# Ordering of loads, banks and slices at the start of the first feed-forward

### What does this kernel compute?

```python
D_MODEL, D_FF, SEQ, DEC_SEQ, DEPTH = 1024, 2816, 2048, 16, 2

def rmsnorm(x, g):
    xf = x.astype(jnp.float32)
    y = xf * lax.rsqrt(jnp.mean(xf * xf, axis=-1, keepdims=True) + EPS)
    return y.astype(x.dtype) * g

def swiglu(h, wg, wu, wd):
    return (jax.nn.silu(h @ wg) * (h @ wu)) @ wd

def run_trunk(x, prm, ...):
    for l in range(DEPTH):
        x = x + 0.5 * swiglu(rmsnorm(x, prm['ffn1_g'][l]), prm['ffn1_wg'][l], prm['ffn1_wu'][l], prm['ffn1_wd'][l])
        h = rmsnorm(x, prm['mix_g'][l])
        y = even_mixer(h, ...) if l % 2 == 0 else odd_mixer(h, ...)
        x = x + y
        x = x + 0.5 * swiglu(rmsnorm(x, prm['ffn2_g'][l]), prm['ffn2_wg'][l], prm['ffn2_wu'][l], prm['ffn2_wd'][l])
    return rmsnorm(x, prm['final_g'])
```

### Which lines change?

- SyncE asks for x tile t only when chunk 4 of tile t - 1 has landed. GpSimd asks for slice 0 at once, for slice 1 when chunk 3 of x tile 0 has landed, for slice 2 at chunk 3 of tile 1, for slice 3 at chunk 3 of tile 3.
- TensorE has a new opening, `ffn_start`, of five pairs. (0, 0) alternates gate and up by chunk. (0, 1) and the gate of (1, 1) are taken together by chunk, in banks 4, 5 and 7; the up of (1, 1) comes behind the gate of (2, 0). Then `FIRST` goes on with (2, 1) and the tiles 2 to 4.
- ScalarE squares all of tiles 0, 1 and 2; GpSimd keeps two chunks of tiles 3 and 4. The sums of squares of tiles 2 to 4 stand at other places of TensorE's order.
- VectorE normalises tile 1 before any product, tile 2 behind the product of (2, 0), tile 3 by halves behind (1, 2) and (2, 2), tile 4 behind (2, 3). Before, tile t + 1 stood by halves behind (0, t) and (1, t).

```diff
--- before.py
+++ after.py
@@ -227,19 +227,29 @@
     return jobs
 
 
-FIRST = 3
+FIRST = [(0, 0), (1, 0), (0, 1), (1, 1), (2, 0), (2, 1)] + [(fl, t) for t in (2, 3, 4) for fl in range(3)]
 EARLY = 2
 
 
 def ffn_steps(i):
 
-    steps = [("gu", 0, fl, t) for t in range(5) for fl in range(FIRST)] if i == 0 else []
+    steps = [("gu", 0, fl, t) for fl, t in FIRST] if i == 0 else []
     for kind, gi, fl in ffn_jobs():
         if kind == "down":
             steps.append((kind, gi, None, None))
-        elif i > 0 or gi > 0 or fl >= FIRST:
+        elif i > 0 or gi > 0 or fl > 2:
             steps += [(kind, gi, fl, t) for t in range(5)]
     return steps
+
+
+NORMED_BEHIND = {(2, 0): (2, 0, 8), (1, 2): (3, 0, 4), (2, 2): (3, 4, 8), (2, 3): (4, 0, 8)}
+
+
+def gu_banks(i, n):
+
+    if i == 0 and n in (2, 3):
+        return ((4, 5), (7, 3))[n - 2]
+    return n % 2, 2 + n % 2
 
 
 def weight_items():
@@ -631,10 +641,59 @@
                 count["gu"] += 1
                 take(b, ("sg", i, f, t))
                 proj(b, w[:, 0], t, xn, [0, 2, 3, 5][i] if f == 0 else None).then_inc(*sig(f"ps{b}", "gate", i, f, t))
-                if f == i == 0 and t < 4:
-                    norm_tile(0, t + 1)
+                if (i, f, t) == (0, 1, 3):
+                    norm_tile(0, 4)
                 take(2 + b, ("h", i, f, t))
                 proj(2 + b, w[:, 1], t, xn).then_inc(*sig(f"ps{2 + b}", "up", i, f, t))
+                if (i, f, t) == (0, 0, 2):
+                    norm_tile(0, 3)
+
+            def ffn_start():
+                w = [wA(("wgu", 0, f)) for f in range(3)]
+
+                pe.wait_ge(*of("load", "wgu", 0, 0))
+                take(0, ("sg", 0, 0, 0))
+                take(2, ("h", 0, 0, 0))
+                t0, n = TT[0]
+                for c in range(DC):
+                    pe.wait_ge(*of("xn", 0, 0, c))
+                    gate = mm(PS[0][:, :n], w[0][:, 0, c, :], xn[:, c, t0:t0 + n], c == 0, c == DC - 1)
+                    if c == DC - 1:
+                        gate.then_inc(*sig("ps0", "gate", 0, 0, 0))
+                    up = mm(PS[2][:, :n], w[0][:, 1, c, :], xn[:, c, t0:t0 + n], c == 0, c == DC - 1)
+                up.then_inc(*sig("ps2", "up", 0, 0, 0))
+
+                pe.wait_ge(*of("load", "wgu", 0, 1))
+                take(1, ("sg", 0, 1, 0))
+                proj(1, w[1][:, 0], 0, xn).then_inc(*sig("ps1", "gate", 0, 1, 0))
+                take(3, ("h", 0, 1, 0))
+                proj(3, w[1][:, 1], 0, xn).then_inc(*sig("ps3", "up", 0, 1, 0))
+                norm_tile(0, 1)
+
+                take(4, ("sg", 0, 0, 1))
+                take(5, ("h", 0, 0, 1))
+                take(7, ("sg", 0, 1, 1))
+                t0, n = TT[1]
+                for c in range(DC):
+                    pe.wait_ge(*of("xn", 0, 1, c))
+                    gate = mm(PS[4][:, :n], w[0][:, 0, c, :], xn[:, c, t0:t0 + n], c == 0, c == DC - 1)
+                    if c == DC - 1:
+                        gate.then_inc(*sig("ps4", "gate", 0, 0, 1))
+                    up = mm(PS[5][:, :n], w[0][:, 1, c, :], xn[:, c, t0:t0 + n], c == 0, c == DC - 1)
+                    if c == DC - 1:
+                        up.then_inc(*sig("ps5", "up", 0, 0, 1))
+                    second = mm(PS[7][:, :n], w[1][:, 0, c, :], xn[:, c, t0:t0 + n], c == 0, c == DC - 1)
+                second.then_inc(*sig("ps7", "gate", 0, 1, 1))
+
+                pe.wait_ge(*of("load", "wgu", 0, 2))
+                take(0, ("sg", 0, 2, 0))
+                proj(0, w[2][:, 0], 0, xn).then_inc(*sig("ps0", "gate", 0, 2, 0))
+                take(3, ("h", 0, 1, 1))
+                proj(3, w[1][:, 1], 1, xn).then_inc(*sig("ps3", "up", 0, 1, 1))
+                norm_tile(0, 2)
+                take(2, ("h", 0, 2, 0))
+                proj(2, w[2][:, 1], 0, xn).then_inc(*sig("ps2", "up", 0, 2, 0))
+                count["gu"] = 5
 
             def ffn_first(i):
                 for kind, gi, fl, t in ffn_steps(i)[:EARLY]:
@@ -652,7 +711,9 @@
                                  hT[gi % 2][:, fl, t0:t0 + n], fl == 0, fl == G - 1)
                     ins.then_inc(*sig(f"ps{b}", "y", i, gi, c, t))
 
-                for kind, gi, fl, t in ffn_steps(i)[EARLY if i > 0 else 0:]:
+                if i == 0:
+                    ffn_start()
+                for kind, gi, fl, t in ffn_steps(i)[EARLY if i > 0 else 5:]:
                     if kind == "gu":
                         gu(i, gi, fl, t)
                         continue
@@ -1119,15 +1180,24 @@
                     f = GROUPS[gi][0] + fl
                     m = TT[t][1]
                     b = n % 2
+                    if i == 0 and n == 2:
+                        norm_squares(0, 2, x_loaded, range(5))
                     act.wait_ge(*of("gate", i, f, t))
                     if n >= 2:
                         gi2, fl2, t2 = jobs[n - 2]
                         act.wait_ge(*of("h", i, GROUPS[gi2][0] + fl2, t2))
-                    act.activation(out=sg[b][:, :m], in_=PS[b][:, :m], func=AF.Silu).then_inc(*sig("sg", "sg", i, f, t))
-                    if i == f == 0 and t < 4:
-                        norm_rstd(0, t + 1)
-                    if i == 0 and f == FIRST - 1 and t < 3:
-                        norm_squares(0, t + 2, x_loaded, range(6))
+                    act.activation(out=sg[b][:, :m], in_=PS[gu_banks(i, n)[0]][:, :m], func=AF.Silu).then_inc(*sig("sg", "sg", i, f, t))
+                    if i == 0:
+                        if (f, t) == (1, 1):
+                            norm_squares(0, 2, x_loaded, range(5, 8))
+                        elif (f, t) == (2, 0):
+                            norm_rstd(0, 2)
+                        elif (f, t) == (0, 2):
+                            norm_rstd(0, 3)
+                        elif (f, t) == (1, 3):
+                            norm_rstd(0, 4)
+                        elif (f, t) in ((2, 1), (2, 2)):
+                            norm_squares(0, t + 2, x_loaded, range(6))
 
             def ffn(i):
                 ffn_silus(i, EARLY if i > 0 else 0, 5 * NF)
@@ -1360,9 +1430,10 @@
                 norm_rstd(5, 2)
                 tail(5, x_ready, lambda: ffn_first(3), 3)
 
-            norm_squares(0, 0, x_loaded, range(6))
+            norm_squares(0, 0, x_loaded)
             norm_rstd(0, 0)
-            norm_squares(0, 1, x_loaded, range(6))
+            norm_squares(0, 1, x_loaded)
+            norm_rstd(0, 1)
             ffn(0)
             even_conv()
             even_attn()
@@ -1421,7 +1492,7 @@
                 b = n % 2
                 dve.wait_ge(*of("up", i, f, t))
                 dve.wait_ge(*of("sg", i, f, t))
-                dve.tensor_tensor(out=hT[gi % 2][:, fl, t0:t0 + m], in0=PS[2 + b][:, :m], in1=sg[b][:, :m],
+                dve.tensor_tensor(out=hT[gi % 2][:, fl, t0:t0 + m], in0=PS[gu_banks(i, n)[1]][:, :m], in1=sg[b][:, :m],
                                   op=ALU.mult).then_inc(*sig("h", "h", i, f, t))
 
             def ffn_first(i):
@@ -1446,9 +1517,10 @@
                         f = GROUPS[gi][0] + fl
                         ffn_product(i, n, gi, fl, t)
                         n += 1
-                        if i == 0 and f < 2 and t < 4:
-                            for c in range(4 * f, 4 * f + 4):
-                                norm_part(0, t + 1, c)
+                        if i == 0 and (f, t) in NORMED_BEHIND:
+                            nt, lo, hi = NORMED_BEHIND[f, t]
+                            for c in range(lo, hi):
+                                norm_part(0, nt, c)
                     elif gi < len(GROUPS) - 1:
                         for c in range(DC):
                             for t in range(5):
@@ -1878,6 +1950,8 @@
             dve.wait_ge(*of("load pv"))
             for c in range(DC):
                 norm_part(0, 0, c)
+            for c in range(DC):
+                norm_part(0, 1, c)
             ffn(0)
             even_conv()
             even_attn()
@@ -1994,7 +2068,7 @@
                     pool.tensor_tensor(out=SQ8[0][:, c, :n], in0=xT[:, c, t0:t0 + n], in1=xT[:, c, t0:t0 + n],
                                        op=ALU.mult).then_inc(*sig("const", "sq", 0, t, c))
 
-            load(0, 2)
+            load(0, 1)
             pool.memset(sumB_f[:], 0.0).then_inc(*sig("const", "const", 0))
             pool.wait_ge(*of("const", 0))
             pool.affine_select(out=sumB_f[:], in_=sumB_f[:], compare_op=ALU.not_equal, fill=1.0, base=0,
@@ -2011,12 +2085,11 @@
             pool.affine_select(out=maskneg[:], in_=maskneg[:], compare_op=ALU.is_ge, fill=NEG, base=0,
                                pattern=[[1, 128]], channel_multiplier=-1).then_inc(*sig("const", "const", 7))
 
-            squares(0)
-            load(2, 3)
-            squares(1)
-            load(3, 4)
-            for t in (2, 3, 4):
-                squares(t)
+            for t in range(1, 4):
+                pool.wait_ge(*of(*x_loaded(3, t - 1 if t < 3 else 3)))
```

(5 more changed lines are left out.)

### What did one profiled run look like?

One profiled execution on the slowest core, in us unless ns is written; L12 is line 12 of the kernel. 1 busy time (PEld: TensorE's weight loads), 2 busy tenths in 40 slices (PEclk: granted clock), 3 DMA queues, 4 the chain that ended last, 5 costly groups with the idle time before them and its releaser, 6 DMA issues.

```text
span 2639.7 us, 46699 instructions; the slowest of 8 cores (2633.7 to 2639.7 us)
## 1 busy us (share of the span) xinstructions
PE 2571.1 (97%) x15779; PEld 1441.0 (55%) x15779; DVE 1222.8 (46%) x2232; ACT 755.1 (29%) x1427; POOL 297.9 (11%) x472
## 2 busy tenths in 40 slices
PE   6999999998999999999999999999999999999997
PEld 3555555555555455555555555555555555555554
DVE  3333242756877653424234442424476762423426
ACT  5111102323777843010113301011352451011013
POOL 2321201023122000000000000000001410000000
PEclk9999999999999999999999999999999999999999
DMA  6523314334135304040321213032273733132123
GB/s 162 93 48 55 65 22 70 104 47 82 32 71 100 62 17 69 17 65 9 60 41 25 45 25 57 17 60 41 75 187 66 184 73 54 23 57 37 25 33 129
DMA packets 112655, 165.09 MB, mean 63 GB/s; under 512 B 44496, under 2 KB 81904, under 8 KB 111536
## 3 DMA queue, kind: packets, MB, share of 16 engines
q0 software_dynamic: 51568, 95.19, 23.2%
q1 hardware_dynamic: 59712, 65.20, 8.0%
q10 hardware_dynamic: 1152, 1.70, 0.2%
HBM read 208.78 MB, written 39.15 MB: 94 GB/s over the span
## 4 chain that ended last, share of the span: by engine, by line
PE 91%; DVE 3%; issue 2%; ACT 2%; DMA 1%; POOL 1%; SPq 1%; DVEq 0%; ACTq 0%; POOLq 0%
PE ps L597 91%; DVE arena L1393 1%; DMA xT<-xT_in 1%; SPq L2172 0%; POOL arena L1937 0%; ACT arena L1216 0%; DMA vv<-arena 0%; DVE arena L1694 0%; ACT xT L1194 0%; DMA yT<-arena 0%; DVE arena L1629 0%; DVE arena L1676 0%; ACT arena L1229 0%; ACT L1101 0%; ACT L1261 0%
## 5 line engine op out<-in xcount | busy, mean ns | idle before, releaser
L597 PE MATMUL ps<-arena,poolA 128*128 128x416 bf16 (+1 forms) x8480 | 1510.8, 339 | 10.7 <-DVE arena L1601 3.3
L597 PEld LDWEIGHTS ps<-arena,poolA 128*128 128x128 bf16 x8480 | 828.2, 98 | 667.2 <-issue 25.9
L597 PE MATMUL ps<-arena,poolB 128*128 128x416 bf16 (+2 forms) x4128 | 722.7, 333 | 0.6 <-issue 0.2
L1424 DVE TENSOR_TENSOR arena<-ps,arena 128x416 bf16<-128x416 f32 (+1 forms) x440 | 258.3, 588 | 933.5 <-PE ps L597 931.5
L1126 ACT ACTIVATE arena<-ps 128x416 bf16<-128x416 f32 (+1 forms) x440 | 226.3, 515 | 1400.6 <-PE ps L597 1391.9
L597 PEld LDWEIGHTS ps<-arena,poolB 128*128 128x128 bf16 x4128 | 394.2, 98 | 315.1 <-issue 10.3
L1441 DVE SCALAR_TENSOR_TENSOR xT<-ps,xT 128x416 f32<-128x416 f32 (+1 forms) x640 | 376.0, 588 | 206.7 <-PE ps L597 206.3
L1986 POOL DMA_DIRECT2D poolA<-wgu x88 | 48.1, 547 | 1532.2 <-PE ps L597 1531.3
L597 PE MATMUL ps<-xT 128*128 128x128 bf16 (+3 forms) x848 | 191.6, 303 | 12.8 <-ACT arena L1216 3.5
L1629 DVE TENSOR_REDUCE arena<-ps 128x1 f32<-128x512 f32 (+2 forms) x320 | 181.0, 605 | 43.7 <-PE ps L597 40.2
L1393 DVE SCALAR_TENSOR_TENSOR arena<-xT,pv_sb,arena 128x416 bf16<-128x416 f32 (+3 forms) x280 | 171.3, 644 | 46.8 <-ACT arena L1103 43.3
(11 more groups left out here) (159 smaller groups left out, 861.7 us busy)
## 6 DMA issues: line engine op xcount, KB each, us to landing
poolA<-wgu POOLq DMA_DIRECT2D x88, 512.0 KB, 6.3
poolB<-wd POOLq DMA_DIRECT2D x88, 256.0 KB, 10.4
xT<-xT_in SPq DMA_DIRECT2D x32, 208.0 KB, 12.7
yT<-arena SPq DMA_DIRECT2D x32, 208.0 KB, 1.9
xT<-x_even SPq DMA_DIRECT2D x6, 1032.0 KB, 7.1
toeplitz<-arena SPq DMA_DIRECT2D x32, 160.0 KB, 6.4
poolA<-ewa POOLq DMA_DIRECT2D x10, 512.0 KB, 6.4
xT<-toeplitz SPq DMA_DIRECT2D x4, 1280.0 KB, 21.2
```

Source lines behind the costliest of these rows:

```text
L597: return pe.matmul(out, lhsT=lhsT, rhs=rhs, start=start, stop=stop, skip_group_check=True)
L1424: dve.tensor_tensor(out=hT[gi % 2][:, fl, t0:t0 + m], in0=PS[2 + b][:, :m], in1=sg[b][:, :m], op=ALU.mult).then_inc(*sig("h", "h", i, f, t))
```

### How fast was the old version?

| | |
|---|---|
| time, median of 3 | 2643.85 us (lowest 2642.93) |
| profiled execution, its own time | 2641.28 us |
| its span, slowest core (3) | 2639.7 us |
| spans of the 8 cores | 2633.7 to 2639.7 us |
| TensorE busy | 2571.1 us, 97% |
| VectorE / ScalarE / GpSimd busy | 46% / 29% / 11% |
| granted clock of TensorE | 0.995 to 0.997 |

### Faster or slower?

Change in run time: +0.37%.

| | before | after |
|---|---|---|
| time, median of the runs | 2642.62 us | 2651.76 us |
| ratio of after to before | | 1.0037, 95% interval 1.0028 to 1.0046 |
| profiled execution, slowest core (3 in both) | 2639.7 us | 2651.1 us |
| spans of the 8 cores | 2633.7 to 2639.7 us | 2643.9 to 2651.1 us |
| granted clock of TensorE, by core | 0.995 to 0.997 | 0.992 to 0.994 |

The medians are 9.1 us apart. The ratio makes 9.8 us of it, as it leaves out the executions in which some cores showed a lower granted clock. The kernel after is slower, by far less than 2%, and outside the range that was forecast. The forecast was 2644 us, no change.

A forecast was written before the change was run, and what follows sets the result against it. Where the change acts, TensorE waits for data at the start; all else is bound by TensorE. A 7.3 us win there is given back by 7.3 us of losses at tiles 2 to 4: 2644.0 us, range 2639.0 to 2649.0.

The forecast's parts named there:

- The start: TensorE's opening until 32.1 us: 72 matmuls done where before had 30, so 42 x 0.174, 7.3 us won.
- The losses, in kind: Later tiles' normalisation moves behind later products on VectorE, so TensorE gets chunks of tiles 2, 3 and 4 late.
- the failed step: Size of the losses at tiles 2, 3 and 4: about 1.6, 1.7 and 4.0 us, together 7.3 us.
- The sum: Losses from 0.59 us a product and 2.34 us per four chunks; tile 4's last chunk 5.4 us later, gate needs 1.4.
- All else shifts along: Everything beyond the start and the losses at tiles 2 to 4 is bound by TensorE and only moves in time.
- The way to slower: First tile's transfer limited by a low starting rate, landing at 17 us: about 3.5 us of win gone, 2647.5 us.

### Why was the prediction wrong?

The main cause of the outcome: in the change VectorE writes the normalised chunks of tiles 3 and 4 behind products that run only once TensorE has ended the tile before, so TensorE stands still at the head of each tile and then works at half clock. With VectorE's order alone moved to earlier products, the stretch from the product of (2, 1) to that of (2, 4) fell from 40.6 to 31.1 us (27.3 us before the change), and the time from 2651.76 to 2645.01 us. With the order of tiles 3 and 4 put back on all three engines it fell to 28.8 us and the time to 2642.01 us.

1. **The start.** The forecast was that tile 0 lands at 13.5 us, the first gate starts at 17.0 us, and 7.3 us are won. ScalarE's last wait for it ended at 13.0 us (its last chunk was squared from 14.6 us on), the first gate started at 17.93 us, and TensorE ended (2, 1) 7.1 us ahead on the slowest core (42.2 against 49.3 us). The size of the win held, in part by luck. The kernel after was later than forecast on the way (the first normalised chunk of tile 1 was there at 29.2 us, not 27.5), and the kernel before was slower than the forecast's 0.178 us a matmul just there: up to 33.6 us its matmuls followed each other at 0.35 us. Either kernel has done 120 matmuls when it ends (2, 1). With the 72 and 30 of them that the forecast counted by 32.1 us, and 0.174 us for each one left, the ends would be 40.5 us after and 47.8 us before; they came 1.7 and 1.5 us later, and the misses cancel.

   The loads were not enough by themselves. With the loads alone asked for in turn, in the old kernel, the first gate came 3 us forward, the product of (2, 1) only 0.8 us, and the time was 2641.87 us, the same as before within its interval. That the win needs the new opening, which does more work per landed tile, is likely but not shown, as the opening with the old loads was not tried.

2. **The losses, in kind.** The forecast named VectorE's order as the loss and put it at tiles 2, 3 and 4. That was right. For tiles 3 and 4 the run with only that order moved shows it; tile 2's order was never put back, and its loss is read from the trace alone.

3. **The losses, in size: the failed step.** The sum had 1.6, 1.7 and 4.0 us for tiles 2, 3 and 4, 7.3 us together, and so gave the whole win back and no more. (By its own terms tile 2 is 5.4 less 2.8 less 1.4, so 1.2 us, and tile 3 is 3.0 less 1.4, so 1.6 us; that is not what failed.) From TensorE's ends of (2, 1), (2, 2), (2, 3) and (2, 4) in both traces of core 3 (before 49.3, 59.0, 68.8, 77.0; after 42.2, 56.7, 72.7, 88.0) each tile took 4.8, 6.2 and about 7.1 us longer, 18.1 together (7.1 ahead turned into 11.0 behind). The difference has these parts:

   - *The clock.* The sum went by 0.174 us a matmul throughout. Behind each of the three waits, in which TensorE got one chunk's matmul in 0.56 us, the granted clock was 0.50 to 0.55, the 1.2 GHz level, and matmuls followed each other at 0.347 us. By their number (8, 14 and 14, counted from the trace to within one or two) that is 1.4, 2.4 and 2.4 us. The forecast put this term at nothing. Kept active by added matmuls, TensorE held 1.00 through the same waits, and the stretch between the two products became 3.5 us shorter, though the whole time fell by 1.1 us only, from 2651.76 to 2650.66 us, within the intervals. So between 3.5 us (measured, with the added matmuls' own cost) and 6.2 us (counted in the trace) of the stretch belong to the clock. The page "TensorE: Matmul & The Clock Gate" of the Trainium skill, section "What's actually happening", has the slower clock as the resting state, which activity lifts. By that, waits at VectorE's pace cost twice, and the trace agrees: 0.54, 0.55 and 0.50 behind the three waits.
   - *ScalarE's queue.* Tile 3's first four chunks stand behind the product of (1, 2), which waits for its Silu, which stands on ScalarE behind Ln, Exp and two table loads of 1.28 us. VectorE sat idle for 5.56 us and began on that product at 56.22 us, 0.5 us before TensorE had ended the tile. The forecast counted four chunks behind (2, 2); all eight came late, and 2.1 us more were lost. At tile 4 the product of (2, 3) waited for its Silu in the same way, which makes up the remaining 0.7 us.
   - *VectorE beside GpSimd.* Tile 2's eight chunks took 5.88 us where the sum had 4.68, with GpSimd squaring two chunks of tile 3 at the same time. That is 1.2 us of the 1.8 us that tile 2 cost over the sum and the clock. Of the rest, 0.5 us is VectorE's wait for ScalarE's root, which the sum left out.

   The parts add up to 6.2 + 2.8 + 1.8 = 10.8 us, the difference of 18.1 and 7.3. They are read from one trace of one core; of the three, experiments took apart only the clock.

4. **All else shifts along.** That held: from the product of (2, 4) to the end, 2559.6 us before and 2560.6 us after, medians of the cores.

5. **The way to slower** that was named, a late landing of tile 0 (2647.5 us), is not what happened. The real one was inside the forecast already, as a term of less than half its size.

### What carries over to other kernels?

When an engine in order feeds TensorE, list for each operand which instruction stands ahead of it and what that one waits for in turn; here a chunk behind a product, behind a Silu, behind two table loads. In this kernel a trickle of matmuls at the feeder's pace cost the wait and then 1.4 to 2.4 us at half clock, so price both from rows at either level. Asking for loads one after another brought the first gate 3 us forward here and left the DMA engines idle for part of the time (mean busy share 0.82 instead of 1.01); by itself it won nothing clear of the noise. When landings move, look again at which engines then work at the same time.

### What did the runs show of the hardware?

- VectorE's normalised chunks (0.56 us a step) slow down when GpSimd reads x at the same time: eight took 5.88 us instead of 4.59, beside two GpSimd squares that took 2.06 us. In the kernel before, four took 2.98 us instead of 2.34 beside such a pair, and with the loads alone asked for in turn 3.58 us. The same two squares took 1.72 us in the kernel before, with VectorE idle for most of them. The page "SBUF — State Buffer" of the Trainium skill, section "SBUF: two separate sides", has a VectorE operation with two inputs in SBUF and a GpSimd operation that reads SBUF exclude each other; the rows agree in kind, as both became slower, the eight chunks by 1.3 us and the two squares by 0.3 us.
- The cores stood further apart when the loads were asked for in turn: the product of (2, 4) started within 2.8 us on the eight cores before, within 5.0 us (73.8 to 78.8) with the loads alone in the old kernel, and within 6.7 us with the gates and the old order of tiles 3 and 4. In the kernel after and the two other runs on it the spread was 3.4 to 3.7 us. Each figure is of one profiled execution, so how much of it the gates do stays open.
- Holding requests back, in the old kernel, took the DMA rate between 15 and 45 us from 267 to 276 down to 206 to 222 GB/s on cores 0 to 3, although bytes and sizes are the same.
- The clock record and the matmuls disagree at the start. In the kernel after, matmuls whose chunks are ready follow each other by 0.35 us, twice the later step, while the granted clock reads 1.00 up to 45 us; the kernel before shows the same between 27 and 33.6 us, and core 3's clock reads 1.00 there too. On core 1 of the kernel before, steps of 0.35 us between 32.4 and 35.5 us go with a reading of 0.56 to 0.59. So the step is that of the 1.2 GHz level, and why the record of the other cores does not show it stays open. The timelines of the kernel after (L607) and of the kernel before (L597), weight loads of those matmuls:

```profile
19.62 0.15 PEld L607 LDWEIGHTS ps<-arena,poolA 128*128 128x128 bf16 x1 [0.20 <-issue]
19.96 0.15 PEld L607 LDWEIGHTS ps<-arena,poolA 128*128 128x128 bf16 x1 [0.20 <-issue]
20.31 0.15 PEld L607 LDWEIGHTS ps<-arena,poolA 128*128 128x128 bf16 x1 [0.20 <-issue]
...
31.22 0.15 PEld L597 LDWEIGHTS ps<-arena,poolA 128*128 128x128 bf16 x1 [0.19 <-issue]
31.56 0.15 PEld L597 LDWEIGHTS ps<-arena,poolA 128*128 128x128 bf16 x1 [0.20 <-issue]
```
